# Two layers of a token mixer and a product-key expert lookup: four token-tile stages, with the next tile's mixer placed between the expert rows of the present one

**Profile.** One profiled execution on the slowest core, in us unless ns is written; L12 is line 12 of the kernel. 1 busy time (PEld: TensorE's weight loads), 2 busy tenths in 40 slices (PEclk: granted clock), 3 DMA queues, 4 the chain that ended last, 5 costly groups with the idle time before them and its releaser, 6 DMA issues.

```text
span 1940.5 us, 20989 instructions
## 1 busy us (share of the span) xinstructions
PE 1628.4 (84%) x5572; PEld 957.7 (49%) x5572; DVE 1195.5 (62%) x3185; ACT 422.3 (22%) x1094; POOL 777.8 (40%) x636
## 2 busy tenths in 40 slices
PE   6999989889886787767669999898998878887786
PEld 5789846445332333323257899464444333333332
DVE  2316257677777877776353062576777778777764
ACT  3443212111111111111034532111111111111111
POOL 5676412334333333333056764123343333433330
PEclk9999999999988999999879999999999788888888
DMA  6345419999999999999633454199999999999994
GB/s 241 131 173 221 174 65 422 420 421 421 421 418 415 399 415 417 411 412 416 266 109 131 171 223 173 54 423 420 421 421 421 420 417 411 404 416 414 417 411 203
DMA packets 82732, 638.32 MB, mean 329 GB/s; under 512 B 9137, under 2 KB 9777, under 8 KB 11313
## 3 DMA queue, kind: packets, MB, share of 16 engines
q0 software_dynamic: 73728, 536.90, 67.1%
q1 hardware_dynamic: 7584, 94.70, 13.0%
q10 hardware_dynamic: 1296, 5.32, 0.7%
HBM read 635.84 MB, written 1.05 MB: 328 GB/s over the span
## 4 chain that ended last, share of the span: by engine, by line
PE 37%; DMA 30%; DVE 11%; issue 10%; POOL 8%; DVEq 2%; ACT 2%; POOLq 1%; ACTq 0%; SPq 0%
DMA arena<-in_peer_uv,ints 29%; PE banks L432 18%; PE banks L666 11%; POOL arena L380 8%; DVE arena L1124 3%; PE banks L622 2%; DVEq L869 2%; PE banks L597 1%; PE banks L572 1%; PE banks L416 1%; DVE small L1110 1%; ACT diag_sb L833 1%; DVE y_sb L1103 1%; DVE y_sb L1107 1%; DMA w_ring<-in_w_in 0%
## 5 line engine op out<-in xcount | busy, mean ns | idle before, releaser
L666 PE MATMUL banks<-arena,diag_sb 128*128 128x512 f32 x2048 | 990.7, 643 | 237.5 <-ACT diag_sb L833 235.7
L380 POOL DMA_INDIRECT arena<-in_peer_uv,ints x512 | 483.2, 944 | 911.9 <-PE banks L666 786.7
L666 PEld LDWEIGHTS banks<-arena,diag_sb 128*128 128x128 f32 x2048 | 415.1, 207 | 795.1 <-issue 495.0
L1124 DVE CUSTOM_DVE_ANT_0 arena<-arena,banks 128x1024 f32<-128x1024 f32 x512 | 612.0, 1219 | 261.5 <-DMA arena<-in_peer_uv,ints 244.0
L368 POOL TENSOR_TENSOR g_lo<-w_ring,g_hi 128x1024 fp32r<-128x1024 f32 x120 | 294.4, 2459 | 213.3 <-ACT g_hi L725 213.0
L825 ACT ACTIVATE small<-small 128x4 f32<-128x4 f32 x128 | 26.4, 206 | 905.2 <-DVE small L1142 905.2
L725 ACT ACTIVATE g_hi<-w_ring 128x1024 fp32r<-128x1024 f32 x120 | 126.8, 1066 | 208.5 <-PE banks L432 201.8
L833 ACT ACTIVATE diag_sb<-const_sb,small 128x128 f32<-128x128 f32 x512 | 163.1, 389 | 31.1 <-DVE small L1149 29.6
L432 PE MATMUL banks<-g_hi,x_hi 128*128 128x512 f32 x288 | 116.5, 404 | 20.1 <-DVE x_lo L935 18.7
L622 PE MATMUL banks<-merged_sb,w_ring 128*128 128x256 f32 (+1 forms) x640 | 121.5, 348 | 2.3 <-ACT merged_sb L704 1.5
L432 PE MATMUL banks<-g_lo,x_hi 128*128 128x512 f32 x288 | 115.3, 400 | 0.0
(11 more groups left out here) (122 smaller groups left out, 1183.7 us busy)
## 6 DMA issues: line engine op xcount, KB each, us to landing
w_ring<-in_w_in SPq DMA_DIRECT2D x26, 2048.0 KB, 7.8
w_ring<-in_peer_w_query SPq DMA_DIRECT2D x8, 2048.0 KB, 10.5
arena<-in_w_out SPq DMA_DIRECT2D x4, 2048.0 KB, 12.1
w_ring<-in_w_ret_out SPq DMA_DIRECT2D x4, 2048.0 KB, 7.7
arena<-in_peer_uv,ints POOLq DMA_INDIRECT x512, 16.0
w_ring<-in_w_moba_out SPq DMA_DIRECT2D x2, 2048.0 KB, 8.9
lnp_sb<-in_ln_g ACTq DMA_DIRECT2D x4, 512.0 KB, 8.0
lnp_sb<-in_ln_b ACTq DMA_DIRECT2D x4, 512.0 KB, 10.1
```

Of the source, the lines that this page charges most:

```text
L380: pool.indirect_dma_start(uv_rows[:, n % UV_RING, :], None, uv_flat, bass.IndirectOffsetOnAxis(ap=idx[h % IDX_BUFS][:, j:j + 1], axis=0)). ...
L666: last = pe.matmul(acc[c][:, hf, :], diags[:, n % DIAGS, :], uv_rows[:, n % UV_RING, D + hf * BLK:D + (hf + 1) * BLK], start=False, stop=( ...
L1124: dve.tensor_tensor_reduce(out=row, in0=row, in1=x_ps, scale=1.0, scalar=0.0, op0=ALU.mult, op1=ALU.add, accum_out=hd[:, j:j + 1])
```

**Old kernel.**

| | before |
|---|---|
| time, median of 3 runs | 1944.19 us (1943.47 to 1945.15) |
| the profiled execution: own time, span | 1942.37 us, 1940.5 us |
| busy: TensorE, VectorE, ScalarE, GpSimd | 1628.4, 1195.5, 422.3, 777.8 us |
| HBM traffic | 635.84 MB read |
| weight loads (page, DMA issues) | 44 loads of 2,048 KB, each weight once per layer |
| mean rate in slices 7 to 18 (experts of layer 0) | 399 to 422 GB/s |
| first expert row's DMA is issued at (timeline) | 280.81 us |
| first dot product of an expert row starts at (timeline) | 298.84 us |

**Computes.**

```python
def token_mixer(x, w_in, w_moba_out, w_ret_out, w_out):
    q_a, k_a, v_a, q_r, k_r, v_r, g_r, gate_a, gate_r = split(x @ w_in)      # 6656 columns, 13 blocks of 512
    y_a = causal_attention(rope(q_a), rope(k_a), v_a)                        # 8 heads of 64, one block of 256
    y_r = silu(g_r) * group_norm(retention(rotate(q_r), rotate(k_r), v_r))   # 4 heads of 128, values of 256
    merged = sigmoid(gate_a) * (y_a @ w_moba_out) + sigmoid(gate_r) * (y_r @ w_ret_out)
    return merged @ w_out

def peer_ffn(x, w_query, sub_keys, expert_u, expert_v):      # per token
    q = (x @ w_query).reshape(L, 8, 2, 128)                  # 8 heads, two half queries
    s = einsum('lhpd,pkd->lhpk', q, sub_keys)                # 128 keys per half
    fin_s, fin_i = top16_of_pairs(top16(s[..., 0, :]), top16(s[..., 1, :]))
    g = softmax(fin_s)
    h = gelu(einsum('ld,lhkd->lhk', x, expert_u[fin_i]))     # 128 expert rows per token
    return einsum('lhk,lhkd->ld', g * h, expert_v[fin_i])

def reference(x, ...):
    for l in range(2):
        x = layer_norm(ALPHA * x + token_mixer(x, ...), ln1_g[l], ln1_b[l])
        x = layer_norm(ALPHA * x + peer_ffn(x, ...), ln2_g[l], ln2_b[l])
    return x
```

**Change tried.** Code.

There are four stages, one for each tile of each layer. In stage s TensorE, ScalarE and VectorE work on tile s's 32 groups of four expert rows, and in each of the groups ("slots") 1 to 23 they do one step of the mixer of tile s+1, for 128 tokens; the queries, scores and selections of the next heads have slots too. Only the mixer of tile 0 stands alone. Each tile reads all weights of its layer, in pieces of 1 MB through a ring of four (a piece is half of a former load). The products are plain float32 matmuls: splitting into high and low parts, and GpSimd's part in it, are gone. The expert ring has 10 slots instead of 12, the accumulator two PSUM banks instead of two for each tile, and the other six banks form one ring for mixer and queries. The dot product reads the token from SBUF (`xs`), not from PSUM. The loop over layers is unrolled.

```diff
-W_RING = 2
-UNIT = KD * BLK
-UV_RING = 12
+PIECE = KD * BLK // 2
+W_RING = 4
+UV_RING = 10
+BANKS = 6
+QUERY_AT = {3: 3, 6: 4, 11: 5, 15: 6, 19: 7, 24: 8, 25: 9, 30: 10}
+SCORE_AT = {4: 3, 7: 4, 12: 5, 16: 6, 20: 7, 25: 8, 26: 9, 31: 10}
+def mix_fills(t, step):
+    return {1: ("xT0", "xT1"), 2: ("q_a",), 3: ("k_a", "q_aT"), 4: ("q_r", "k_aT"), 5: ("k_r", "q_rT"),
+            6: ("k_rT", "s0", "s1"), 7: (("s2", "s3") if t else ()) + ("v_a",),
+            8: (("sc0", "sc1") if t else ("sc0",)) + ("v_r0",), 9: ("pT0", "pT1"),
+            10: (("pT2", "pT3") if t else ()) + ("v_r1",), 11: ("g_r0",), 12: ("g_r1", "ya"),
+            13: ("yaT", "yr0", "yr1", "gate_a0"), 14: ("gate_a1",), 15: ("gate_r0",), 16: ("yrT0", "yrT1"),
+            17: ("gate_r1",), 18: ("br_a0", "br_a1"), 19: ("br_r0",), 20: ("br_r1",), 21: ("mix0",),
+            22: ("mix1",) if t else ("mix1", "keys"), 23: ("x1T0", "x1T1")}[step]
...
# GpSimd
-                for n in range(N_GRAN):
-                    w, hi, lo = granule(n)
-                    pool.wait_ge(hi_done, l * N_GRAN + n + 1)
-                    pool.sem_inc(order, 1)
-                    pool.tensor_tensor(lo, w, hi.bitcast(F32), ALU.subtract).then_inc(lo_done, 1)
...
# TensorE
-                    for n, (a, b) in enumerate(((0, 0), (0, 1), (1, 0))):
-                        mm = pe.matmul(bank, x_part[a], w_part[b], start=first and n == 0, stop=last and n == 2)
+            def by_rows(tile, unit, lhs):
+                bank = start((tile, unit))
+                for half in range(2):
+                    part = piece(tile, unit, half).rearrange("p (k n) -> p k n", n=BLK)
+                    for k in range(4):
+                        last = pe.matmul(bank, lhs[:, 4 * half + k, :], part[:, k, :],
+                                         start=(half + k == 0), stop=(half == 1 and k == 3))
+                    last.then_inc(full((tile, unit)) if half else half_used, 1)
+            def by_columns(tile, unit, half, fill, rhs):
+                bank = start(fill) if half == 0 else bank_of(fill)
+                part = piece(tile, unit, half).rearrange("p (k n) -> p k n", k=KD)
+                for c in range(2):
+                    o = bank[:, (2 * half + c) * P:(2 * half + c + 1) * P]
+                    for k in range(KD):
+                        last = pe.matmul(o, part[:, k, c * P:(c + 1) * P], rhs[:, k, :],
+                                         start=(k == 0), stop=(k == KD - 1))
...
+            for _ in mixer(0):
+                pass
...
+            for stage in range(TILES):
+                mix = mixer(stage + 1) if stage + 1 < TILES else iter(())
+                for slot in range(SLOTS):
+                    if slot in SCORE_AT and here(stage, SCORE_AT[slot]):
+                        score(stage * PH + SCORE_AT[slot])
+                    if slot in QUERY_AT and here(stage, QUERY_AT[slot]):
+                        query(stage * PH + QUERY_AT[slot])
+                    if slot in MIX_STEPS:
+                        next(mix, None)
+                    weighted_rows(stage * PH + slot // N_GROUP, slot % N_GROUP)
...
# ScalarE, in each slot
+                    if slot == 0 and stage:
+                        act.wait_ge(uv_used, stage * PH * NSEL)
+                        act.activation(xs[:, (stage - 1) % NT, :], acc.rearrange("p a n -> p (a n)"),
+                                       ACT.Copy).then_inc(acc_out, 1)
+                    tanh_of(head, g)
+                    diagonals(head, g)
+                    if slot in MIX_STEPS:
+                        next(mix, None)
...
# VectorE
-                        dve.tensor_tensor_reduce(out=row, in0=row, in1=x_ps, scale=1.0, scalar=0.0, op0=ALU.mult,
-                                                 op1=ALU.add, accum_out=hd[:, j:j + 1])
+                    dve.tensor_tensor_reduce(out=row, in0=row, in1=xs[:, head // PH % NT, :], scale=1.0, scalar=0.0, op0=ALU.mult,
+                                             op1=ALU.add, accum_out=hd[:, j:j + 1])
...
+                for slot in range(SLOTS):
+                    head, g = stage * PH + slot // N_GROUP, slot % N_GROUP
+                    dots(head, g)
+                    before_tanh(head, g)
+                    weights(head, g)
+                    if slot == 0 and stage:
+                        dve.wait_ge(acc_out, stage)
+                        second_norm(stage - 1, xs[:, (stage - 1) % NT, :])
+                    for h, quarter in SELECT_AT.get(slot, ()):
+                        if here(stage, h):
+                            select(stage * PH + h, quarter)
+                    if slot in GATE_AT and here(stage, GATE_AT[slot]):
+                        gates(stage * PH + GATE_AT[slot])
+                    if slot in MIX_STEPS:
+                        next(mix, None)
```

More of the change, by code:

```diff
@@ L36 @@
 DEPTH = 2
-IN_WIDTH = 6656
 BLK = 512
@@ L71 @@
-UV_RING = 12
+TILES = NT * DEPTH
 GROUP = 4
 N_GROUP = NSEL // GROUP
+SLOTS = PH * N_GROUP
+HEADS = TILES * PH
+UV_RING = 10
 DIAGS = 2 * GROUP
[L75 to L106, removed]
@@ new lines, with here @@
+QUERY_AT = {3: 3, 6: 4, 11: 5, 15: 6, 19: 7, 24: 8, 25: 9, 30: 10}
+SCORE_AT = {4: 3, 7: 4, 12: 5, 16: 6, 20: 7, 25: 8, 26: 9, 31: 10}
+SELECT_AT = {4 * h - 7 + q: ((h, q),) for h in range(2, PH) for q in range(4)}
+SELECT_AT.update({0: ((1, 3),), 26: ((8, 0),), 27: ((8, 1),), 28: ((8, 2), (8, 3)), 29: ((9, 0),), 30: ((9, 1),),
+                  31: ((9, 2),)})
+GATE_AT = {4 * h - 3: h for h in range(1, PH + 1)}
+EXP_AT = {4 * h - 4: h for h in range(1, PH + 1)}
+def here(stage, h):
+    return h < PH or stage + 1 < TILES
@@ new lines, in plan, with query, mix @@
+def plan():
+    pieces, fills = [], []
+    def query(head):
+        pieces.append((head // PH, "query", head % PH))
+        fills.append(("q", head))
+    def mix(tile, step):
+        pieces.extend((tile,) + p for p in MIX_PIECES.get(step, ()))
+        fills.extend((tile, f) for f in mix_fills(tile % NT, step))
+    for step in MIX_STEPS:
+        mix(0, step)
+    query(0)
+    query(1)
+    fills.extend((("s", 0), ("s", 1)))
+    query(2)
+    fills.append(("s", 2))
+    for stage in range(TILES):
+        for slot in range(SLOTS):
+            if slot in SCORE_AT and here(stage, SCORE_AT[slot]):
+                fills.append(("s", stage * PH + SCORE_AT[slot]))
+            if slot in QUERY_AT and here(stage, QUERY_AT[slot]):
+                query(stage * PH + QUERY_AT[slot])
+            if slot in MIX_STEPS and stage + 1 < TILES:
+                mix(stage + 1, slot)
+    return pieces, fills
@@ L133, with piece_end @@
+PIECES, FILLS = plan()
+PIECE_NO = {p: n for n, p in enumerate(PIECES)}
+FILL_NO = {f: n for n, f in enumerate(FILLS)}
+BANKS = 6
+def piece_end(n):
+    tile, unit, half = PIECES[n]
+    if unit == "query":
+        return ("q", tile * PH + half), None
+    if unit == "moba":
+        return (tile, f"br_a{half}"), None
+    if half:
+        return (tile, unit.replace("ret", "br_r")), None
+    return None, sum(h == 0 and u not in ("query", "moba") for _, u, h in PIECES[:n + 1])
 CONSTS = {}
@@ L207, in build @@
[L207 to L215, removed]
@@ new lines, in start, with piece, transposes @@
+            def start(fill):
+                n = FILL_NO[fill]
+                if n >= BANKS:
+                    pe.wait_ge(bank_used[n % BANKS], n // BANKS)
+                return bank_of(fill)
+            def piece(tile, unit, half):
+                n = PIECE_NO[(tile, unit, half)]
+                pe.wait_ge(w_in[n % W_RING], 16 * (n // W_RING + 1))
+                return w_ring[:, n % W_RING * PIECE:(n % W_RING + 1) * PIECE]
+            def transposes(tiles, fill):
+                bank = start(fill)
+                for c, part in enumerate(tiles):
+                    last = pe.transpose(bank[:, c * P:(c + 1) * P], part, ident)
+                last.then_inc(full(fill), 1)
@@ new lines, in mixer, with moba_scores, moba_transposes @@
+            def mixer(i):
+                t = i % NT
+                keep = (t + 1) * P
+                if i < NT:
+                    pe.wait_ge(x_in[t], 16)
+                else:
+                    pe.wait_ge(ln2_done, i - NT + 1)
+                for g in range(2):
+                    transposes([xs[:, t, (4 * g + c) * P:(4 * g + c + 1) * P] for c in range(4)], (i, f"xT{g}"))
+                yield
+                wait_used(pe, (i, "xT1"))
+                by_rows(i, "q_a", xT)
+                yield
+                by_rows(i, "k_a", xT)
+                wait_used(pe, (i, "q_a"))
+                transposes([rot[:, 0, c * P:(c + 1) * P] for c in range(4)], (i, "q_aT"))
+                yield
+                by_rows(i, "q_r", xT)
+                wait_used(pe, (i, "k_a"))
+                transposes([rot[:, 1, c * P:(c + 1) * P] for c in range(4)], (i, "k_aT"))
+                yield
+                by_rows(i, "k_r", xT)
+                wait_used(pe, (i, "q_r"))
```

(289 more changed lines are left out.)

1240 lines of the change are left out of this document (394 added, 846 removed), and 5 rows, old and new, of the table MIX_PIECES.

**Estimate beforehand.** The prediction took DMA and TensorE as nearly level limits of the overlapped stages, plus 4% for handovers: first dots at 232 + 3 x 450 + 320 for the last stage + 14 = 1916 us, range 1860 to 1990.

**Outcome.** The edit saved 3.9% of the run time.

| | before | after |
|---|---|---|
| time, median | 1943.83 us | 1868.10 us (4 runs, 1866.16 to 1872.64) |
| ratio, 95% interval | | 0.9614 (0.9595 to 0.9632) |
| profiled execution, span | 1940.5 us | 1865.7 us |
| HBM read | 635.84 MB | 731.26 MB |
| first expert dot product | 298.84 us | 192.72 us |

The kernel is 76 us faster, 3.9%. The forecast was 1916 us, 28 us faster.

A forecast was written before the change was run, and what follows sets the result against it.

The forecast's parts named there:

- DMA sets an overlapped stage: Overlapped stages: 134 MB of expert rows plus 46 MB of weight loads, 180 MB at 420 GB/s, take 430 us.
- TensorE close behind: Overlapped stages: expert rows 225, wide matmuls 77, narrow 82, attention and transposes 28; 412 us at full clock, 443 at 0.93.
- Handovers between engines add 4%: Overlapped stages: each slot hands work around all engines, adding 4% to nearly level DMA and TensorE, giving 450 us per stage.
- The token operand in SBUF costs the dot product nothing: Expert-row dot products on VectorE: 1219 ns each, should cost about the same from SBUF; VectorE stays near 290 us.
- The lone mixer of tile 0: Start of kernel: about 165 us TensorE work, some 40 us start, norms, handovers, then queries and selection; first dots near 232 us.
- The last stage 320 us, and 14 us for the last group, norm and output: End of kernel, no overlap: 128 rows at 2.5 us take 320 us, then 14 us for last group, norm and output.
- The way to a slower kernel: Overlapped stages: uneven slots take 17 us against DMA's 14.5; stage about 485 us, time 2020 us; slower by over 0.2%: chance 0.29.

**Why the prediction missed the size of the gain.**

**What decided the outcome.** The kernel after is faster (1868.1 against 1943.8 us) because three of the four mixers now run while expert rows are fetched. With that overlap undone and all else kept it took 2134 us, so the overlap is worth 266 us, and without it the rest of the change costs 190. That run also took the next tile's queries and selection out from between the expert rows, where the kernel before had them for the second tile of each layer; at 27 us each, as in the one lone part of the kernel after, these two are an estimated 54 of the 190 us. The weights read once per tile instead of once per layer (95 MB more with the norm parameters) are not what makes its lone parts long: the DMA share there is 0.68 to 0.74, and TensorE, busy 161 to 171 of their 189 to 193 us, never waits there for a piece of weights. An overlapped stage of 443 us is set by DMA: with half of the matmuls of the projections left out the time did not move (1867.7 us); with half of the weight fetches left out it fell by 49 us and stopped where TensorE was 95% busy; with both left out it fell by 162 us, at 412 to 417 GB/s again. So DMA is the first limit of such a stage, and TensorE comes some 16 us behind it.

**DMA sets an overlapped stage, 180 MB at 420 GB/s, 430 us: right.** Its stages moved 411 to 419 GB/s at a DMA share of 1.00, and the norm parameters and keys, which the sum had left out, make it 183 MB and 434 us.

**TensorE close behind, 412 us at full clock, 443 at 0.93: close, a little too much.** It was busy 404 to 412 us at a granted clock of 0.96 to 0.97, so less than 412 at full clock. The fear that a clock of 0.93, as in the expert stages before, would raise TensorE above DMA was not borne out: the clock of the overlapped stages stayed higher.

**Handovers between engines add 4%, 450 us per stage: a little too much.** The stages took 443 to 445 us, 2% above the 434 of the transfers; that these 2% are handovers is not shown. The three together are 18 us shorter than forecast.

**The token operand in SBUF costs the dot product nothing: right.** 1224 ns against 1219.

**The lone mixer of tile 0, 165 us of TensorE work and 40 us of start, norms and handovers, first dots at 232 us: wrong, and the step that failed.** The first dot product started at 192.7 us. TensorE's work in that mixer was 143 us. The forecast does not say what the 165 were added up from. Its own terms for a stage, 412 us less 225 for the expert rows and 30 for the four blocks of queries, leave 157, so some of the queries, counted again behind it, may be in the 165; tile 0 also has one key tile to attend to, and not two. Start, norm and handovers were 22 us, not 40: TensorE idles 10.5 us before its first product with weights, some 8 us for the norm and its neighbours, and 4 us in all between. Queries, selection and the first gather took 27 us, as forecast. This term alone is 39 of the 50 us by which the forecast lies above the profiled span of 1865.7 us; the others are 18 too many in the overlapped stages and 7 too few from the last stage on.

**The last stage 320 us, and 14 us for the last group, norm and output: about right.** From its first dot product to the end of its last one it took 323 us, then the rest 19 us. It ran at 385 GB/s over its window, which includes this tail.

**The way to a slower kernel, slots of 17 us where DMA needs 14.5, 485 us per stage: didn't occur.** A slot took 13.9 us on average (444 us for 32), and the DMA share of the stages was 1.00, so the 10 expert slots and 4 weight pieces were enough; how uneven the slots are was not read. With the load of both DMA and TensorE lowered the same rings let a stage run in 387 us, so they weren't near their limit at 443.

The forecast had the direction and the mechanism. A net gain of some 75 us is the difference of 301 us of DMA time won and 227 us of transfers added, and 39 us too many in one lone part were enough to bring the forecast gain from 67 us down to 28.

**What to carry to other kernels.**

Where a kernel alternates between a stretch bound by one resource and a stretch bound by another, count for each resource its total work: here 731 MB at 421 GB/s give a floor of 1737 us for the overlapped kernel, and of the 129 us left over some 74 are in the one part that can't be overlapped (192.7 us at 259 GB/s), so that part deserves the most careful sum. Reading data twice can be worth it when it buys overlap (227 us paid, 301 us won). When two resources both look full, take work from each in turn: here only DMA, which set the time, answered, and the chain of waits, with TensorE at 61%, had not told which.

The Trainium skill, "Perfetto Trace Analysis", section Optimization Strategy, advises to interleave stretches whose most contended engine differs; the 266 us that the overlap is worth here agree.

**What the runs showed of the hardware.**

**VectorE slowed beside GpSimd arithmetic.** Before, operations of VectorE with two operands in SBUF were much slower in the mixer, where GpSimd subtracted. Groups of the kernel before:

```profile
L1006 DVE TENSOR_TENSOR arena<-arena,t 128x256 f32<-128x256 f32 x16 | 36.6, 2290 | 1.2
...
L920 DVE TENSOR_TENSOR merged_sb<-merged_sb,t 128x512 f32<-128x512 f32 x16 | 22.0, 1375 | 1.2
...
L912 DVE TENSOR_TENSOR merged_sb<-banks,const_sb 128x512 f32<-128x512 f32 x16 | 11.1, 692 | 90.7 <-PE banks L432 89.4
```

The last of them has one operand in PSUM and was not slow. One of the slow ones beside GpSimd, from the timeline:

```profile
157.80 2.43 POOL L368 TENSOR_TENSOR g_lo<-w_ring,g_hi 128x1024 fp32r<-128x1024 f32 x1 [12.05 <-ACT g_hi L725]
158.07 2.43 DVE L1006 TENSOR_TENSOR arena<-arena,t 128x256 f32<-128x256 f32 x1
```

The same two slow operations after, where GpSimd only issues DMAs:

```profile
L775 DVE TENSOR_TENSOR rm_sb<-rm_sb,t 128x512 f32<-128x512 f32 x16 | 11.1, 693 | 1.2
...
L853 DVE TENSOR_TENSOR gr_sb<-gr_sb,t 128x256 f32<-128x256 f32 x16 | 6.8, 425 | 1.2
```

2290 ns became 425 and 1375 became 693. The Trainium skill, "SBUF — State Buffer", section SBUF: two separate sides, says that VectorE and GpSimd share a pair of ports as an exclusive lock, which an operation of VectorE with two SBUF inputs takes against a GpSimd operation that reads SBUF; these rows agree. No run here changed it alone. The other side of it may be in the gathers: issuing one took GpSimd 944 ns on average before and 1149 ns after, since when the dot products have had both operands in SBUF. That this is the cause was not tried; the DMA share of 1.00 in the overlapped stages shows that it cost no DMA time there.

**The granted clock followed the load of TensorE within the same time.** With less TensorE work and DMA as the limit the clock of the stages fell from 0.96-0.97 to 0.91-0.92, and of 61 us of work taken out per stage only 36 to 44 showed as less busy time, so a TensorE with slack looked busier than its work; with the DMA load lowered too it was 0.96 again.
